# A streamed hybrid layer: projections dealt by an account of landings, score steps in halves, and a stream laid three by three

## The edit

There are three parts. First, the account in `make_schedule` is extended: it tracks for each unit when its transfer lands (two units together, and not before the slot is free), and when the readers of each PSUM bank are done, with costs for each kind of step; fillers may also be dealt two at a time where it was one, and of 40 backlogs the one whose account ends earliest is taken. Second, a score step is in two halves, S and S2, the second behind the next step's key turn. Keys of the memory stage alternate between two PSUM banks; one bank of retention scores is copied to SBUF by ScalarE, so that sparse attention's second half can write there; the group aq gets the second projection bank. Third, three transfers are interleaved in memory: each of the 128 rows of a transfer is 8 KB as before, and the next row begins 24 KB further on instead of 8 KB. Bytes and matmuls are the same.

```diff
@@ -75,14 +75,18 @@
 PT_ROUNDS = ((0,), (1, 3), (2,))
 
 PAIRS = 6
+WOVEN = 3
 LAG, TILES = 3, 5
 
 
 
-COST = {"T": 0.55, "S": 2.05, "U": 2.1, "turn": 0.5, "PT": 0.5, "xt": 0.5, "mt": 0.5, "spread": 0.4, "ik": 0.95,
-        "idx": 0.5, "spare": 0.4, "score": 1.0, "iw": 1.0, "iw2": 0.3, "key": 1.05, "val": 0.95}
-MEMORY_COST = {"T": 0.35, "S": 0.8, "U": 0.85}
-PROJECTION_COST, LANDING = 0.91, 1.555
+COST = {"T": 0.53, "S": 1.2, "S2": 0.9, "U": 2.15, "turn": 0.55, "PT": 0.55, "xt": 0.55, "mt": 0.55, "spread": 0.5, "ik": 1.0,
+        "idx": 0.55, "spare": 0.4, "score": 1.1, "iw": 1.0, "iw2": 0.3, "key": 0.97, "val": 0.93}
+MEMORY_COST = {"T": 0.3, "S": 0.45, "S2": 0.4, "U": 0.9}
+READING = {"xt": 2.1, "mt": 2.1, "PT": 2.1, "ik": 1.2, "idx": 1.1, "turn": 1.3, "spread": 2.0, "spare": 1.3, "iw": 0.6,
+           "iw2": 0.6, "score": 2.0}
+PROJECTION_COST, UNIT_US, FIRST_LANDED, SHORTEST_FETCH = 0.875, 1.55, 10.7, 7.0
+COPIED, SPLIT_UP, GROUP_READ = 1.1, 2.0, 1.3
 MEM_FILLS, KEPT_BACK = 7, 4
 TURN_AFTER, NORM_AFTER = 3, 5
 IN_ORDER = ("xt", "mt", "spread", "iw", "iw2", "PT", "ik", "idx", "score", "spare", "total", "turn")
@@ -113,31 +117,68 @@
     items, units, jobs = [], [], []
     later = []
     clock, pe, turned = 0, 0.0, 0
-    landed, used = [6.0], []
+    landed, used, unit_at = [], [], {}
+    second = None
+    kz_at = tr_at = tiles_at = misc_at = 0.0
+    group_at = [0.0, 0.0]
 
     def emit(*item):
-        nonlocal pe
+        nonlocal pe, kz_at, tr_at, tiles_at, misc_at
         items.append(item)
-        in_memory = item[0] in MEMORY_COST and item[1] >= 32
-        if item[0] != "unit":
-            pe += (MEMORY_COST if in_memory else COST).get(item[0], 0)
-        if item[0] == "turn":
+        kind = item[0]
+        cost = (MEMORY_COST if kind in MEMORY_COST and item[1] >= 32 else COST).get(kind, 0)
+        if kind != "unit" and cost:
+            if kind in IN_ORDER:
+                pe = max(pe, misc_at)
+            if kind in ("xt", "mt"):
+                pe = max(pe, landed[unit_at["x" if kind == "xt" else "m", item[1] // 2]])
+            elif kind == "T":
+                pe = max(pe, kz_at)
+            elif kind == "S":
+                pe = max(pe, tr_at, tiles_at)
+            pe += cost
+            if kind in IN_ORDER:
+                misc_at = pe + READING[kind]
+            if kind in ("xt", "mt"):
+                if item[1] % 2 == 0:
+                    tiles_at = misc_at
+                used[unit_at["x" if kind == "xt" else "m", item[1] // 2]] = pe
+            elif kind == "T":
+                tr_at = pe + SPLIT_UP
+        if kind == "turn":
             items.append(("post", item[1]))
-        elif item[0] in IN_ORDER:
+        elif kind in IN_ORDER:
             items.append(("read", item))
 
     def after(delay, *item):
         later.append((clock + delay, item))
 
     def unit(*what):
-        nonlocal clock, pe
-        free = used[len(units) - 2 * PAIRS] if len(units) >= 2 * PAIRS else 0
-        landed.append(max(landed[-1], free) + LANDING)
+        nonlocal clock, pe, kz_at
+        u = len(units)
+        if u % 2:
+            landed.append(landed[-1])
+        elif u < 2 * PAIRS:
+            landed.append(FIRST_LANDED + UNIT_US * u)
+        else:
+            free = max(used[u - 2 * PAIRS], used[u - 2 * PAIRS + 1])
+            landed.append(max(landed[-1] + 2 * UNIT_US, free + SHORTEST_FETCH))
         if what[0] in KEPT:
-            used.append(max(landed[-1], pe) + 4)
+            unit_at[what] = u
+            used.append(pe)
         else:
+            if what[0] == "key" and what[1] != M:
+                pe = max(pe, tr_at)
+            elif what[0] not in ("key", "val") and what[2] == 0:
+                if second or what[0] == "aq":
+                    group_at.reverse()
+                pe = max(pe, group_at[0])
             pe = max(pe, landed[-1]) + COST.get(what[0], PROJECTION_COST)
             used.append(pe)
+            if what[0] == "key":
+                kz_at = pe + COPIED
+            elif what[0] != "val":
+                group_at[0] = pe + GROUP_READ
         emit("unit", len(units))
         units.append(what)
         clock += 1
...
@@ -209,31 +250,47 @@
             n += 1
 
     reserve = MEM_FILLS + KEPT_BACK
-    waiting = deque([("ik", 7), ("idx", 0), ("PT", R, 0), ("PT", R, 1), ("PT", R, 2)] +
-                    [("idx", n) for n in range(1, 8)] + [("score",)])
+    waiting = deque([("ik", 7), None, ("PT", R, 0), ("PT", R, 1), ("PT", R, 2)] +
+                    [("idx", n) for n in range(8)] + [("score",)])
 
     def one_waiting():
-        if waiting:
-            emit(*waiting.popleft())
-
-    def key_step(n, kept=None, turns=()):
+        it = waiting.popleft() if waiting else None
+        if it:
+            emit(*it)
+
+    def key_step(n, kept=None, turn=None):
 
         unit("key", *KSTEPS[n])
         emit("keys out", n)
         if kept is not None:
             unit(*kept)
-        if n not in (0, 2 * KT):
+        if n >= 2 * KT:
+            catch_up(1, reserve)
+            if n > 2 * KT:
+                emit("S", n - 1)
+                emit("S2", n - 1)
+            emit("T", n)
+            emit("tsplit", n)
+            if turn:
+                emit(*turn)
+            return
+        if n:
             emit("S", n - 1)
         else:
             fill(1)
-        for it in turns[:1]:
-            emit(*it)
         emit("T", n)
         emit("tsplit", n)
+        if n:
+            emit("S2", n - 1)
+            if KSTEPS[n - 1] == (R, KT - 1):
+                emit("shared bank")
+        if turn:
+            emit(*turn)
 
     def last_key_step(n):
         catch_up(2, 0, False)
         emit("S", n)
+        emit("S2", n)
 
     def value_step(s, first):
         emit("U", s)
...
@@ -260,11 +317,11 @@
                 emit("iw")
             elif t == 1:
                 emit("iw2")
-            catch_up(4 if t < LAG else 3 if t == LAG else 1, reserve, False)
-            if fresh:
-                emit("xt", t + 1)
+            catch_up(4 if t < LAG else 3 if t == LAG else 2, reserve, False)
+        if fresh and t < LAG:
+            emit("xt", t + 1)
         if t >= LAG:
-            key_step(KSTEP_AT[A, t - LAG])
+            key_step(KSTEP_AT[A, t - LAG], None, ("xt", t + 1) if fresh and t < KT else None)
         if t == 4:
             emit("decay")
         elif t == 16:
@@ -275,13 +332,12 @@
         elif t > 15:
             one_waiting()
         if t >= LAG:
-            catch_up(1, reserve, False)
+            catch_up(2, reserve, False)
         if t > 15:
             one_waiting()
     last_key_step(2 * KT - 1)
 
 
-    second = None
     for s in range(32):
         value_step(s, 0)
         if s == 0:
@@ -319,13 +375,11 @@
 
     for a in range(KT):
         kept = a in (3, 7, 11)
-        key_step(2 * KT + a, ("m", (a + 1) // 4) if kept else None, (("mt", (a + 1) // 2),) if kept else ())
+        turn = ("mt", (a + 1) // 2) if kept else ("mt", a // 2 + 1) if a in (4, 8, 12) else None
+        key_step(2 * KT + a, ("m", (a + 1) // 4) if kept else None, turn)
         if a == 12:
             emit("factors", 0)
             after(2, "spread", 0)
-        catch_up(1, reserve)
-        if kept:
-            emit("mt", (a + 1) // 2 + 1)
     last_key_step(3 * KT - 1)
     after(1, "softmax", M)
     after(2, "exps", M)
@@ -349,16 +403,12 @@
         after(1, "rows", g)
     flush()
     emit("total")
-    return (items, units, jobs, second), left
+    return (items, units, jobs, second), max(pe, landed[-1])
 
 
 def even_schedule():
 
-    for n in range(80):
-        schedule, left = make_schedule(0.25 * n)
-        if left > KEPT_BACK:
-            return make_schedule(0.25 * max(n - 1, 0))[0]
-    return schedule
+    return min((make_schedule(0.25 * n) for n in range(8, 48)), key=lambda made: made[1])[0]
 
 
 SCHEDULE, UNITS, JOBS, SECOND = even_schedule()
@@ -385,7 +435,7 @@
 GROUP_BANKS = []
 for _group in GROUPS:
     _new = next(u for u, w in enumerate(UNITS) if w[:2] == _group) >= SECOND
-    GROUP_BANKS.append(GROUP_B if _new and GROUP_BANKS[-1] == GROUP_A else GROUP_A)
+    GROUP_BANKS.append(GROUP_B if _group[0] == "aq" or _new and GROUP_BANKS[-1] == GROUP_A else GROUP_A)
 
 
 def group_before(p):
...
@@ -580,6 +630,9 @@
         def columns(m):
             return 4 * T if m == M else 8 * T
 
+        def keys_bank(n):
+            return KEYS + (n % 2 if n >= 2 * KT else 0)
+
         def t_parts(n):
 
             each = columns(KSTEPS[n][0])
@@ -627,10 +680,10 @@
                         sp.wait_ge(used, WEIGHT[before] + 1)
                 if v == len(UNITS) // 2 - 1:
 
-                    sp.dma_start(raw[:, slot, 0, :], stream[v, :, 0, :]).then_inc(raw_in[slot], 16)
-                    sp.dma_start(raw[:, slot, 1, :], stream[v, :, 1, :]).then_inc(last_in, 16)
```

(73 more changed lines are left out.)

## What the kernel has to compute

```python
h = rms_norm(x, pre_norm_w)                      # x: (1, 512, 2048)
z = h @ w_in                                     # 16 column groups
(rq, rk, rv, rg, aq, ak, av, ag, iq, ik, iw, mq, mg, g_ret, g_dsa, g_mem) = split(z)
y_ret = silu(rg) * head_group_norm(retention(rq, rk, rv))        # 8 heads of 128
y_dsa = silu(ag) * dsa_attention(aq, ak, av, iq, ik, iw, 128)    # top 128 keys of each row
y_mem = silu(mg) * memory_cross_attention(mq, mem)               # 4 heads of 256
merged = (sigmoid(g_ret) * (y_ret @ w_up_ret) + sigmoid(g_dsa) * (y_dsa @ w_up_dsa)
          + sigmoid(g_mem) * (y_mem @ w_up_mem))
out = x + rms_norm(merged @ w_o, post_norm_w)
```

## Baseline

| | |
|---|---|
| median of 3 runs | 667.63 us (667.09 to 741.87) |
| the profiled execution | 666.27 us, span of its slowest core 664.5 us |
| spans of the eight cores | 661.2 to 664.5 us |
| TensorE busy | 593.9 us (89%), granted clock 0.983 to 0.990 of full |
| VectorE, ScalarE, GpSimd busy | 170.5, 152.9, 20.1 us |
| queue of the stream | 209.50 MB, 94.5% of 16 DMA engines' span |
| read from memory | 208.96 MB, 315 GB/s over the span |
| chain that ended last | TensorE 64%, DMA 23%, VectorE 6%, ScalarE 5% |

### Profiler output for the unedited kernel

The page is one execution under the profiler, slowest core; times in us unless marked ns, Lnnn a source line. Parts: engine busy times, 40 slices in busy tenths (PEclk is TensorE's granted clock), DMA queues, the critical chain, the costliest instruction groups (busy, mean ns, idle before and its releaser), DMA issues.

```text
span 664.5 us, 9756 instructions; the slowest of 8 cores (661.2 to 664.5 us)
## 1 busy us (share of the span) xinstructions
PE 593.9 (89%) x4080; PEld 347.9 (52%) x4080; DVE 170.5 (26%) x328; ACT 152.9 (23%) x326; POOL 20.1 (3%) x23
## 2 busy tenths in 40 slices
PE   4589989999999986999999999999988889996674
PEld 2135567756556653644566556666655556851121
DVE  2211333232221246321591314000123232021002
ACT  1112354323232320312111211111344412200010
POOL 1000200000000000000000000000000000000000
PEclk9989999999999999799999999999999999999999
DMA  8999996969999999699999999999999999999994
GB/s 255 341 342 334 348 333 223 305 204 327 347 342 346 344 308 319 224 306 323 344 337 344 343 314 331 333 339 343 326 316 334 333 299 334 321 296 345 343 349 153
DMA packets 29565, 210.12 MB, mean 316 GB/s; under 512 B 3409, under 2 KB 3537, under 8 KB 4305
## 3 DMA queue, kind: packets, MB, share of 16 engines
q1 hardware_dynamic: 29522, 209.50, 94.5%
HBM read 208.96 MB, written 0.52 MB: 315 GB/s over the span
## 4 chain that ended last, share of the span: by engine, by line
PE 64%; DMA 23%; DVE 6%; ACT 5%; issue 1%; SPq 0%; DVEq 0%; ACTq 0%
PE ps L894 24%; DMA raw<-stream 23%; PE ps L1030 7%; PE ps L911 6%; PE ps L1009 5%; PE ps L1010 4%; PE ps L1011 4%; PE ps L965 3%; PE ps L966 2%; PE ps L967 2%; PE ps L925 2%; ACT sq_scrap L692 2%; DVE tr L1316 1%; ACT tr L743 1%; PE ps L939 1%
## 5 line engine op out<-in xcount | busy, mean ns | idle before, releaser
L894 PE MATMUL ps<-raw,own 128*64 128x512 f32 x832 | 201.8, 613 | 15.6 <-DMA raw<-stream 13.2
L894 PEld LDWEIGHTS ps<-raw,own 128*64 128x64 f32 x832 | 54.2, 139 | 108.1 <-issue 81.5
L1316 DVE SCALAR_TENSOR_TENSOR tr<-ps,nw,tr 128x512 fp32r<-128x512 f32 (+1 forms) x48 | 31.6, 659 | 147.3 <-ACT tr L743 147.3
L761 ACT ACTIVATE ut<-ps,nw 128x512 f32<-128x512 f32 (+1 forms) x48 | 29.6, 616 | 146.6 <-PE ps L1011 146.6
L911 PEld LDWEIGHTS ps<-raw,q 128*64 128x64 f32 x768 | 43.6, 138 | 33.1 <-issue 29.7
L911 PE MATMUL ps<-raw,q 128*64 128x128 f32 x768 | 52.6, 279 | 6.8 <-DVE tr L1316 5.6
L965 PE MATMUL ps<-tile,tr 128*128 128x256 f32 (+3 forms) x160 | 55.8, 349 | 0.0
L1009 PE MATMUL ps<-pt_hi,xh 128*128 128x256 f32 (+3 forms) x160 | 53.3, 333 | 0.7 <-DVE mark L1408 0.7
L1030 PE MATMUL ps<-raw,ut 128*64 128x128 f32 x768 | 52.3, 279 | 0.0
L966 PE MATMUL ps<-tile,tr 128*128 128x256 f32 (+3 forms) x160 | 50.7, 317 | 0.0
L967 PE MATMUL ps<-tile,tr 128*128 128x256 f32 (+3 forms) x160 | 50.6, 316 | 0.0
(11 more groups left out here) (175 smaller groups left out, 486.6 us busy)
## 6 DMA issues: line engine op xcount, KB each, us to landing
raw<-stream SPq DMA_DIRECT2D x197, 1024.0 KB, 10.4
raw<-stream SPq DMA_DIRECT2D x2, 512.0 KB, 15.9
ik_raw<-ikw SPq DMA_DIRECT2D x1, 640.0 KB, 22.7
x_again<-own_rows SPq DMA_DIRECT2D x1, 512.0 KB, 3.3
out<-o_rows SPq DMA_DIRECT2D x2, 256.0 KB, 2.0
cst<-consts SPq DMA_DIRECT2D x1, 130.0 KB, 4.3
nw<-norms SPq DMA_DIRECT2D x1, 20.0 KB, 3.3
post_row<-post_w SPq DMA_DIRECT2D x1, 8.0 KB
```

Of the source, the lines that this page charges most:

```text
L761: nc.scalar.activation(dst, src, ACT.Copy, scale=nw[:, col:col + 1]).then_inc(u_ready, 1)
L894: ins = mm(ps[T * par:T * par + T, GROUP_BANKS[p], :], rows[:, k, :], w[:, GC * par:GC * par + GC], start=k == 0, stop=k == units_of(name) ...
L1316: V.scalar_tensor_tensor(out=lo, in0=ps[:, KEYS, 0:columns(m)], scalar=nw[:, col:col + 1], in1=hi.bitcast(F32), op0=ALU.mult, op1=ALU.subt ...
```

## Timing with the edit

Run time went down by 2.6%.

The changed kernel took 650.18 us (median of 4 runs, 648.6 to 651.09) against 667.36 us before; the ratio is 0.9742, with a 95% interval of 0.9717 to 0.9767. That is 17.2 us, 2.6% faster. One run of the kernel before, at 741.87 us, fell in a slower state of the chip, and all ratios here are of fast runs alone.

The account below looks back on a forecast made before the run. The prediction took the stream to bound the kernel, with TensorE close behind. From 667.6 us it took 8 for the account, 3 for the halved steps and 4 for the layout: 652.6, forecast as 653 us, 80% between 638 and 666.

Parts of the forecast that it names:

- That the stream bounds the kernel: Whole kernel: 208.96 MB at some 341 GB/s need about 613 us of the 664.5 us span, with TensorE close behind.
- That gaps and waits would cancel: Dealing of projections: counting late landings and waits should partly cancel stream gaps against TensorE's 30.9 us of waits for the stream.
- The account at 8 us: Slow slices in the key steps and the turn to values: new dealing wins back half of about 17 us lost.
- The halved steps at 3 us: Score steps: work behind the key turn covers the splits, removing waits for tr and some for tile; perhaps 3 us.
- the 6.6 us for the turned tokens: TensorE's waits for tile, 6.6 us: some of them can go through the halved score step.
- The layout at 4 us: Stream reads: rows of 8 KB spaced by 24 KB may be read faster; 4 us, the least certain term.
- the spread of 304 to 349 GB/s among slices at full DMA share: Stream rates before the change: taken as a sign that where the rows lie in memory may matter.
- The feared outcome on the other side: Strided rows read slower: full slices fall 3% to some 331 GB/s, 613 us become 631, about 671 us in all.
- the hole at 262 to 282 us: Turn from scores to values, DMA 0.74 busy: the ring is full of units that TensorE has yet to read.

## Review

### Why the prediction was right in its sum and wrong in its parts

The forecast was 653 us, within 638 to 666, with faster by over 2% as the likeliest outcome at 0.54; the kernel took 650.18 us. The main cause of the outcome: the order in which TensorE gets its work lets it stand less between steps, so slots of the ring that takes the stream come free in time and the holes of the stream are filled or shallower. TensorE's waits for single results of VectorE (for the turned tokens, for the turned keys and for one low part of the index keys) fell from 6.6 + 5.6 + 6.4 to 0 + 1.0 + 3.2 us. The changed kernel is 6.3 MB further at 600 us, 18.5 us at 341 GB/s. It took three layers. Taken off the changed kernel one after the other they measured 4.1 us for the new account, 4.3 us for the halved score steps, and 8.9 us for all that was left: the order of single items, the banks and the layout.

**That the stream bounds the kernel, and that the gain is its holes closed: right.** The prediction counted about 17 us lost in three slices of the stream and hoped for half of it back. By its own rates (223, 204 and 224 against 341 GB/s, slices of 16.6 us) it is 18 us. Two of the holes closed and the third, at the turn from scores to values, became shallower, from 224 to 276 GB/s. That gaps and waits would cancel was wrong: the wait for the stream at the projections did not shrink but grew, from 30.7 to 33.5 us on the mean of the cores. What went were the waits for VectorE.

**The account at 8 us: too large.** With the account of before put back into the changed kernel its ratio to the kernel before was 0.9803 instead of 0.9742, 4.1 us; with the halves joined as well, the account made a difference of 5.7 us. What it does is seen from 100 to 125 us. With the old account the DMA share there was 0.67 at 213 GB/s although the halves were in; with the new one it is 0.99 at 316. But a hole is not a loss of its full size: the kernel with the old account moved 3.5 MB less than the changed one from 75 to 230 us, and 1.9 MB more from 230 to 350 us. Half of the holes' 17 us was more than that.

**The halved steps at 3 us: the right size.** The changed kernel with the halves joined and the order of units held was 2.7 us slower (ratio 0.9782). Under the old account the halves brought 4.3 us (0.9867 to 0.9803). The two intervals of the first pair overlap a little (0.9717 to 0.9767 and 0.9762 to 0.9802), so 2.7 us is the less certain number. What each is worth depends on whether the other is in: the halves 2.7 or 4.3 us, the account 4.1 or 5.7 us. A reason may be that what the halves save can only be used where the dealing puts a filler; no run shows that. The right size is in part luck: the 6.6 us for the turned tokens, some of which the prediction booked here, went by another part of the change (below).

**The layout at 4 us: wrong.** Rows 24 KB apart alone gave ratio 0.9984 (0.997 to 0.9997), and the changed kernel with them back at 8 KB took 648.87 us. The prediction read the spread of 304 to 349 GB/s among slices at full DMA share as a sign that the place of the rows might matter. The spread is in fact 296 to 349, and with the new layout alone it is the same. The feared outcome on the other side, strided rows read 3% slower, did not come either; its 671 us still had the 4 us of gain from the same layout in it, and without them comes to about 675. The Trainium skill, in DMA: Bandwidth & Descriptors, section Latency and other measured facts, tells of copies between tensors in memory with rows of 16 KiB: 207 GB/s at a row pitch of 512 KiB, 164 at 2 MiB, 103 at 4 and 8 MiB. The pitches here are 8 and 24 KB, and no run here tests such large ones.

**What the prediction left out: most of 8.9 us.** With neither the new account nor the halves the kernel still took 8.9 us less than before (ratio 0.9867), and the prediction had counted nothing for this but its 4 us for the layout. It took the hole at 262 to 282 us for one like the others, a full ring that a busy TensorE had yet to read. But TensorE had stood still there, for 6.4 us, until VectorE had the low part of the index keys (ik_lo), as the timeline of the kernel before shows (start, us, then idle before it and its cause):

```profile
257.70 2.75 PE L894 MATMUL ps<-raw,own 128*64 128x512 f32 x12
266.82 0.79 PE L1081 MATMUL ps<-ik_hi,iq_s 128*128 128x512 f32 x1 [6.37 <-DVE ik_lo L1444]
```

The change moves that one product, the first of the index scores, behind the next steps. With only this product moved back, the changed kernel took 652.39 us: 2.6 us more, with one wait of 6.6 us where it has one of 3.2 us. The second part is the memory stage. In the kernel before TensorE waited there for turned tokens (tile) and for turned keys (tr):

```profile
PE ps L939 <- DVE tile L1323: 5.0, 3, 1.7
PE ps L911 <- DVE tr L1316: 2.0, 11, 0.2
```

The three waits for tile stand between the two token turns of a pair, which write the same PSUM bank one soon after the other:

```profile
509.81 0.60 PE L939 MATMUL ps<-cst,raw 128*128 128x128 f32 x4
...
513.30 0.66 PE L939 MATMUL ps<-cst,raw 128*128 128x128 f32 x4 [1.67 <-DVE tile L1323]
```

The change spreads each pair over two key steps with more work between, and gives the keys two banks in turn. With the memory stage of the change put into the kernel before (two key banks, fillers between key and score step, token turns moved) both waits were gone there and the kernel had the ratio 0.9925, 5.0 us less. The units of the earlier stages were dealt otherwise in that run too, which cancels in bytes, and which of the three parts brings how much wasn't tried. The prediction had seen these 5.0 us of waits for tile as part of its 6.6 and booked them under the halves, which don't touch this stage: there both halves of a score step stay together.

Memory stage and index product make 5.0 + 2.6 us, against 8.9 measured for everything but halves and account, which includes the layout. The rest, some 1.3 us, is the layout (1.1 us alone, nothing in the changed kernel), the token turns of the earlier stages and the bank of group aq, or noise. The two figures come from different kernels, so their sum is a size and not a proof. So the sum came out within 3 us by luck: a term up to double its size (8 for 4.1 to 5.7 us) and one that was next to nothing (4 us) stood for two that were not counted (5.0 and 2.6 us).

### What to carry to other kernels

Where a stream bounds the kernel, add up bytes moved by stage in both kernels: here the difference at a common time, over the full rate, was the gain within a microsecond, and it named the stages. Then read the waits of TensorE inside each hole before giving all holes one cause; here one was a single product placed too early, and in one stage two turns into the same bank stood too close together. A hole that is refilled later costs less than its size. A long wait of an engine that seems fully used can cost time when the slots of the ring depend on that engine.

### What the runs showed of the hardware

The place of the rows in memory, 8 or 24 KB apart, changed the time by about 1 us in 667 in one kernel (ratio 0.9984, 0.997 to 0.9997) and by nothing clear of noise in the other (0.9737 against 0.9742), with eight cores reading at some 340 GB/s each. The busy share of the DMA queue differed by more, 97.3% with rows 24 KB apart and 95.6% with rows 8 KB apart, at spans of 646.8 and 646.9 us for the same bytes. In the kernel before it was 94.5% with 8 KB and 94.1% with 24 KB, so this share doesn't follow the layout, nor a difference of two points the time.

With the first index product moved back, TensorE stood for 6.6 us, and its granted clock was 0.57 in the 12 us around that, 1.00 in the 20 us before and in the 20 us after. In the kernel before the same product took 0.79 us behind such a stand; the median of its eight is 0.497. The Trainium skill, in TensorE: Matmul & The Clock Gate, section Part 1: The HAM clock gate, says that the gate passes half of the pulses or all of them, 1.2 or 2.4 GHz; a mean of 0.57 agrees with a stretch mostly at the lower level. In the changed kernel the wait at this place is 3.2 us, and the granted clock from 247 to 265 us is 0.91:

```profile
247.00:265.00 18.00, 14.80 (x92) 8.73 (x88) 9.78 (x19) 4.15 (x7) 0.00 (x0) 0.91 0.98 324
```

A busy share near one was no proof that the work couldn't go faster. From 75 to 150 us TensorE was busy for 72.2 us of 75 before, and yet 18 products of 512 columns more fitted into the same 75 us in the changed kernel. Their busy time is 3.9 us more (28.8 against 24.9), while only 2.8 us had shown as idle. The shown durations overlap, as 102 products of 605 ns make 24.9 us of busy time, so small gaps can hide in them.
